# Second branch's attention scores: two heads of different key groups issued as a pair on the two halves of TensorE's rows

## The edit

The items of the grouped branch are reordered: for each of four head positions and each query tile, the head of key group 0 and the head of key group 1 follow each other. At every second item the scores of both are issued: two banks are taken, then come the two score products, one on rows 0 to 63 of the array and one on rows 64 to 127, and then the two mask products. All else of the pipeline keeps its step for each item; ScalarE copies out a query tile's result after that tile's new last item.

```diff
         ITEMS = [("diff", h, q) for h in range(DIFF_H) for q in range(NT)] + \
-                [("nsa", h, q) for h in range(NSA_H) for q in range(NT)]
+                [("nsa", g * HPG + j, q) for j in range(HPG) for q in range(NT) for g in range(G)]
-        LAST_DIFF, LAST_NSA = DIFF_H * NT - NT, N_ITEMS - NT
+        LAST_DIFF, FIRST_NSA = DIFF_H * NT - NT, DIFF_H * NT
+        LAST_NSA = {ITEMS.index(("nsa", NSA_H - 1, q)): q for q in range(NT)}
...
+            def open_scores(n):
+                width = (ITEMS[n][2] + 1) * P
+                bank = fill_next(("scores", n), "aux")
+                return bank.ap[:, 0:2 * width].rearrange("p (c w) -> p c w", c=2)
+
+            def mask_scores(n, s):
+                width = s.shape[2]
+                pe.wait_ge(masks_set, 1)
+                filled(("scores", n), te.matmul(s[:, :, width - P:width], ident_r[:, :],
+                                                after_r[:, :].unsqueeze(1).to_broadcast([P, 2, P]),
+                                                start=False, stop=True, skip_group_check=True))
...
+            def nsa_scores(first):
+
+                for t in range(NT):
+                    taken(("nqT", t))
+                taken("keys")
+                opened = [(n, open_scores(n)) for n in (first, first + 1)]
+                for n, s in opened:
+                    kind, h, q = ITEMS[n]
                     rows = slice((h // HPG) * DH, (h // HPG + 1) * DH)
-                    te.matmul(s, nqT[rows, h % HPG, tile(q)], kswT[rows, :, 0:width],
+                    te.matmul(s, nqT[rows, h % HPG, tile(q)], kswT[rows, :, 0:(q + 1) * P],
                               start=True, stop=False, skip_group_check=True)
-                filled(key, te.matmul(s[:, :, width - P:width], ident_r[:, :],
-                                      after_r[:, :].unsqueeze(1).to_broadcast([P, 2, P]),
-                                      start=False, stop=True, skip_group_check=True))
+                for n, s in opened:
+                    mask_scores(n, s)
...
             for n in range(N_ITEMS + 3):
-                if n < N_ITEMS:
-                    item_scores(n)
+                if n < FIRST_NSA:
+                    diff_scores(n)
+                elif n < N_ITEMS and (n - FIRST_NSA) % G == 0:
+                    nsa_scores(n)
...
-                if LAST_NSA <= m:
-                    q = m - LAST_NSA
+                if m in LAST_NSA:
+                    q = LAST_NSA[m]
```

More of the change, by code:

```diff
@@ L671, in turn_yb @@
                 turn(("yb", q, 0), [pj[:, q, O_NQ + k * P:O_NQ + (k + 1) * P] for k in range(4)])
-            def item_scores(n):
-                kind, h, q = ITEMS[n]
[L675 to L690, removed]
+            def open_scores(n):
+                width = (ITEMS[n][2] + 1) * P
+                bank = fill_next(("scores", n), "aux")
+                return bank.ap[:, 0:2 * width].rearrange("p (c w) -> p c w", c=2)
@@ new lines, in mask_scores, with diff_scores @@
+            def mask_scores(n, s):
[4 more added lines that the diff above has]
+                                                start=False, stop=True, skip_group_check=True))
+            def diff_scores(n):
+                kind, h, q = ITEMS[n]
+                s = open_scores(n)
+                for t in range(NT):
+                    taken(("dqT", t))
+                    taken(("dkT", t))
+                for c in range(2):
+                    te.matmul(s[:, c, :], dqT[:, h, c, tile(q)], dkT[:, h, 0:(q + 1) * P],
+                              start=c == 0, stop=False, skip_group_check=True)
+                mask_scores(n, s)
```

## The program it belongs to

```python
def nsa_attention(q, kc, vc, ks, vs, kw, vw):        # q: B, S, G=2, hpg=4, dh=64
    ...
        ss = jnp.einsum('bqghd,bqgnld->bqghnl', qb, ksel).astype(jnp.float32) * scale
        ...
        ps = jax.nn.softmax(ss, axis=-1)
        o_s = jnp.einsum('bqghnl,bqgnld->bqghd', ps, vsel)
        ...
        sw = jnp.einsum('bqghd,bkgd->bqghk', qb, kwb).astype(jnp.float32) * scale
        pw = jax.nn.softmax(jnp.where(wmask, sw, NEG_INF), axis=-1)
        o_w = jnp.einsum('bqghk,bkgd->bqghd', pw, vwb)
```

## Where the time went without the edit

| | |
|---|---|
| time, median of 3 | 761.02 us (760.86 to 761.23) |
| the profiled execution | 759.83 us, span 758.5 us |
| TensorE busy | 711.2 us, 94% of the span |
| VectorE busy | 521.5 us, 69% |
| ScalarE busy | 367.6 us, 48% |
| mean granted TensorE clock | 0.991 of full speed |
| the grouped branch's items, scores first issued to last | 122.7 to 185.6 us |

### One profiled run, no edit

The page is one execution under the profiler, slowest core; times in us unless marked ns, Lnnn a source line. Parts: engine busy times, 40 slices in busy tenths (PEclk is TensorE's granted clock), DMA queues, the critical chain, the costliest instruction groups (busy, mean ns, idle before and its releaser), DMA issues.

```text
span 758.5 us, 9227 instructions
## 1 busy us (share of the span) xinstructions
PE 711.2 (94%) x3543; PEld 582.6 (77%) x3543; DVE 521.5 (69%) x798; ACT 367.6 (48%) x609; POOL 60.8 (8%) x100
## 2 busy tenths in 40 slices
PE   4899999999999999999999979899798999999996
PEld 3787886777777878888888858697677888887885
DVE  5664666655688777877677586765688677775745
ACT  4553555556445544353545435554454555533531
POOL 2452000300001100000000030001100000000000
PEclk9999999999999999999999989999999999999999
DMA  9858632332337687784867757464336555538451
GB/s 320 299 186 282 212 116 93 112 111 77 108 118 275 237 315 275 261 313 156 277 219 261 273 140 277 137 227 166 111 115 207 178 171 200 184 126 304 156 191 56
DMA packets 78716, 148.72 MB, mean 196 GB/s; under 512 B 3284, under 2 KB 13824, under 8 KB 78544
## 3 DMA queue, kind: packets, MB, share of 16 engines
q1 hardware_dynamic: 76464, 142.85, 54.3%
q0 software_dynamic: 1776, 4.58, 2.1%
q10 hardware_dynamic: 432, 0.70, 0.3%
HBM read 147.07 MB, written 1.05 MB: 195 GB/s over the span
## 4 chain that ended last, share of the span: by engine, by line
PE 72%; DVE 14%; ACT 5%; issue 3%; DMA 3%; POOL 2%; SPq 0%; DVEq 0%; ACTq 0%; POOLq 0%
PE bank L478 17%; PE bank L480 17%; PE bank L479 17%; PE bank L506 7%; DVE weights_low L1735 6%; PE bank L508 4%; ACT weights_high L1116 3%; PE bank L530 3%; PE bank L692 1%; DMA raw_weights<-in_w_in 1%; PE bank L727 1%; DMA raw_weights<-in_w_ff 1%; PE bank L797 1%; DVE ada_acc L2043 1%; DVE uT L1756 1%
## 5 line engine op out<-in xcount | busy, mean ns | idle before, releaser
L1735 DVE TENSOR_TENSOR weights_low<-raw_weights,weights_high 128x1024 fp32r<-128x1024 f32 (+4 forms) x222 | 257.6, 1177 | 141.7 <-ACT weights_high L1116 140.1
L1116 ACT ACTIVATE weights_high<-raw_weights 128x1024 fp32r<-128x1024 f32 (+4 forms) x222 | 224.2, 1021 | 165.7 <-PE bank L480 118.1
L478 PE MATMUL bank<-weights_high,uT 128*128 128x512 f32 (+4 forms) x560 | 223.3, 399 | 12.2 <-DVE weights_low L1735 6.1
L480 PE MATMUL bank<-weights_low,uT 128*128 128x512 f32 (+4 forms) x560 | 212.8, 380 | 0.0
L479 PE MATMUL bank<-weights_high,uT 128*128 128x512 f32 (+4 forms) x560 | 212.4, 379 | 0.0
L478 PEld LDWEIGHTS bank<-weights_high,uT 128*128 128x128 f32 x560 | 107.2, 191 | 35.4 <-DVE weights_low L1735 10.2
L480 PEld LDWEIGHTS bank<-weights_low,uT 128*128 128x128 f32 x560 | 106.8, 191 | 19.5
L479 PEld LDWEIGHTS bank<-weights_high,uT 128*128 128x128 f32 x560 | 107.1, 191 | 17.1 <-issue 1.7
L478 PE MATMUL bank<-weights_high,hidden_high 128*128 128x512 f32 x216 | 86.0, 398 | 0.4 <-DVE weights_low L1735 0.4
L480 PE MATMUL bank<-weights_low,hidden_high 128*128 128x512 f32 x216 | 84.1, 390 | 0.0
L479 PE MATMUL bank<-weights_high,hidden_low 128*128 128x512 f32 x216 | 84.1, 389 | 0.0
(11 more groups left out here) (265 smaller groups left out, 635.0 us busy)
## 6 DMA issues: line engine op xcount, KB each, us to landing
raw_weights<-in_w_ff SPq DMA_DIRECT2D x32, 1024.0 KB, 5.3
raw_weights<-in_w_in SPq DMA_DIRECT2D x24, 1024.0 KB, 6.4
raw_weights<-in_w_ada SPq DMA_DIRECT2D x24, 1024.0 KB, 7.3
raw_weights<-in_w_gate SPq DMA_DIRECT2D x10, 1024.0 KB, 5.4
raw_weights<-in_w_up SPq DMA_DIRECT2D x10, 1024.0 KB, 5.7
raw_weights<-in_w_down SPq DMA_DIRECT2D x10, 1024.0 KB, 5.4
raw_weights<-in_w_out SPq DMA_DIRECT2D x8, 1024.0 KB, 5.0
raw_weights<-in_w_in SPq DMA_DIRECT2D x4, 528.0 KB, 5.8
```

The lines of the kernel that those rows point to most:

```text
L478: te.matmul(dst, xh, wh, start=u["opens"] and j == 0, stop=False)
L480: last = te.matmul(dst, xh, wl, start=False, stop=u["closes"] and j == u["kn"] - 1)
L1116: sc.activation(high[:, at, 0:u["kn"] * u["n"]].rearrange("p (k n) -> p k n", k=u["kn"]), W.view(u["slab"])[:, u["at"]:u["at"] + u["kn"], ...
L1735: v.tensor_tensor(l, W.view(u["slab"])[:, u["at"]:u["at"] + u["kn"], :], h.bitcast(F32), ALU.subtract).then_inc(unit_low, 1)
```

## A guess before measuring

TensorE was taken to bound the stretch from 144.41 to 188 us. The terms -5.9 - 0.8 - 0.4 + 1 + 0.5 gave about -5.6 us, so 755.4 us, range 752.6 to 758.8.

## Timing with the edit

Change in run time: -0.89%.

The changed kernel took 753.42 us (median of 6 runs, 753.10 to 754.66) against 760.77 us (759.42 to 761.23) for the kernel before: a ratio of 0.9911, with an interval of 0.9898 to 0.9923. It is faster, as forecast, and inside the range; the forecast was 755.4 us.

The account below looks back on a forecast made before the run.

Parts of the forecast that it names:

- The two halves of a pair run together: Second branch's 16 score products, 13.4 us of TensorE's path: one of each pair disappears, 6.7 us, less second loads: -5.9 us.
- The second mask product of a pair escapes its late weight load: Mask products behind the score products on TensorE: the second of each pair saves at least 0.1 us, -0.8 us in sum.
- TensorE's 0.7 us wait for the differential branch's sums may vanish: Wait before line 714: may go, as the second query tile's values start one item later; counted as -0.4 us.
- Given back: 1 us for exponentials needed a step earlier while ScalarE also carries weight splits; 0.5 us of gain lost before 142 us.
- The prediction's strongest way to a slower kernel: Row halves don't overlap and every pair waits about 0.4 us for its second bank: 764 us; slower at all, 0.04.

## Looking back

### Why the prediction was right in direction and range, and where its sum failed

The main cause of the gain: two score products with 64-row operands, one on each half of TensorE's rows, run at the same time when they are direct neighbours. The changed kernel took 753.42 us against 760.77 in the first comparison, and 755.7 and 755.5 against 760.0 in two later ones. A pair costs 1.06 us where its two products took 1.05 us each, and 0.63 where they took 0.63 each. In sum the 16 score products fell from 13.4 to 6.8 us on the engine that bounds the stretch, the 76.1 us from the first grouped score product to the last value product. A neighbour on the same half saves 1.6 us of that, and running on two halves the other 5.0. It is shown by taking it away, in two ways: with pairs of heads on the same half of the rows, and banks, steps and masks as in the changed kernel, the kernel took 759.85 us, and with a full-height mask product put between the two halves 760.3 us, against 755.7 for the changed kernel and 759.95 for the one before.

Step by step, what was forecast and what came (forecast, measured):

- **The two halves of a pair run together, -5.9 us; measured -6.65.** It was argued from column tiles, which overlapped, to row halves, and that carried. The 0.1 us a pair allowed for a second weight load did not appear: the four loads of a pair lay within 0.30 us.
- **The second mask product of a pair escapes its late weight load, -0.8 us; measured -0.85.** Two masks side by side take 0.34 us from start to start, one alone 0.22.
- **TensorE's 0.7 us wait for the differential branch's sums may vanish, -0.4 us at half weight; measured 0.** It moved from the second query tile's first values to those of the first tile and stayed 0.7 us long.
- **Given back: 1 us because a pair needs its second bank a step early, 0.5 us where the chain ran over VectorE and ScalarE ahead of 142 us, +1.5 us; measured +3.75.** This is the step that failed: the term was mis-sized. TensorE's waits in the stretch rose from 1.45 to 5.2 us: 2.0 us for the second bank in three pairs, up to 1.2 us in one; 1.0 us for an item's scaled probabilities; 0.7 us more for the split of the next products' inputs. By place, 1.3 us of the rise came up to 142 us and 2.5 us behind it. The prediction named ScalarE's weight splits beside the banks but did not size them, and did not ask how far ScalarE and VectorE lag once TensorE becomes quicker. They carry weight splits of 1.0 and 1.2 us each between the steps of an item, and in the trace the chain of waits went over to them. No run took the splits away, so that they are the reason is read from the chain.

So -6.65 - 0.85 + 3.75 = -3.75 us; TensorE's other products in the stretch took 57.7 us in both kernels. The stretch was 72.3 to 72.4 us in three profiles of the changed kernel against 76.1 and 76.2 in two of the kernel before. The predicted sum was -5.6. The first comparison gave -7.35 and the later ones, with 10 and 8 runs of the changed kernel, -4.25 and -4.5. Their intervals barely miss the first one's: an interval from one comparison did not cover what another gave. That the forecast lay as near to the first time as it did is partly luck: a give-back that was sized too small met a first comparison that was larger than the change. Of that first comparison's excess the profiles account for 2.1 us in an unchanged part, where TensorE came to its full clock at 21.0 us in place of 16.2 and the first products took 0.32 us in place of 0.17, and for 0.6 us behind the stretch. That its other runs differed for the same reasons was not shown; it stays open.

Two other causes were thinkable and fell. The new order of the items alone gave 759.86 us against 759.95. Issuing both items' scores early and the masks as neighbours, without the overlap, gave 759.85: there the neighbours saved 1.6 us and the masks 0.85, and the waits took 2.1 us back. The prediction's strongest way to a slower kernel, 764 us with halves that don't overlap and pairs that wait 0.4 us each, would thus have come out as no change, since neighbours on the same rows still save 0.2 us a pair.

The Trainium skill's page "TensorEngine Tiling (Array Packing)" says under Key Properties that different tiles can load weights and multiply in parallel, and under Theoretical Speedup gives up to 2x for a small dimension of at most 64. This case's traces agree: 13.4 to 6.8 us is 1.98x. The same page, under PSUM Bottleneck, warns that after a 4x speedup on TensorE the emptying of PSUM may become the bottleneck. Here the score products gained 2x, and the 2.0 us of waits for the exponentials that empty the banks point the same way.

### What to carry to other kernels

Products that use only half of the array's rows are to be direct neighbours, on different halves, with nothing full-height between them; then the pair costs what one did. Here each product of a pair had a bank of its own, and a shared one was not tried. Before counting such a gain, take each stage's slack on the engines that empty the banks: where they also carry other work in queues of their own, half of the saving can come back as waits (3.75 of 7.5 us here), and a pair that needs its second bank a step early is the first to meet it. When profiles of two kernels differ ahead of the changed code, compare stretches between the same two instructions, not spans, and check from where on the trace records the clock at all.

### What the runs showed of the hardware that was not expected

- The overlap of row halves is complete for float32 products of two passes each, issued one product after the other: 1.06 us for four passes against 1.05 for two. One full-height product between them takes it away: 13.3 us in sum, against 6.8 with overlap and 13.4 apart.
- Two such products on the same half, side by side, take 1.91 us, where two apart take 2.10.
- The full-height load that follows half-height passes starts late however many there are: 0.76 us after the last load in the pair shown, with overlap as with the same half. The Trainium skill's page "TensorEngine Tiling (Array Packing)", Key Properties, says that a change of the tiling mode drains TensorE. Here the first mask behind a pair takes 0.22 us to the next start and the second 0.12; a mask with a half-height product behind it takes 0.31 us, and with a full-height one 0.22. So each change of height costs about 0.1 us, which agrees.
- Profiles of one program differ by more than 2 us in parts that no edit touches: the stretch began at 120.6, 123.1 and 121.1 us in three profiles of the changed kernel. TensorE's clock rose to its full level at 21.0 us in one profile and at 16.2 in another, and fell again at different places: with pairs on the same half it did so within the stretch, from 158.5 to 161.9 us, behind a 1.2 us idle of TensorE that ended at 157.0 us. In the changed kernel the same idle ended at 152.8 us and the clock stayed at 1.00, so the idle alone does not bring it about.
- The windows show a clock of 1.00 where the trace has no record of it: before 20.98 us in the profile of the kernel before, while products took the 0.32 us that they take at 0.50.
